# Rotated queries of two tiles on the two halves of the partitions, their score products of 64 rows side by side

### What does this kernel compute?

```python
q_nope = q[..., :MLA_NOPE]
q_rope = apply_rope(q[..., MLA_NOPE:], cos[:, :, None, :], sin[:, :, None, :])
q_lat = jnp.einsum('bshn,chn->bshc', q_nope, w_uk)
q_cat = jnp.concatenate([q_lat, q_rope], axis=-1)
k_cat = jnp.concatenate([c_kv, k_rope], axis=-1)
...
sc = jnp.einsum('bqhc,bkc->bhqk', q_blk, k_cat, preferred_element_type=jnp.float32) * MLA_SCALE
sc = jnp.where(key_pos[None, :] <= q_pos[:, None], sc, neg)
a = jax.nn.softmax(sc, axis=-1).astype(c_kv.dtype)
return jnp.einsum('bhqk,bkc->bqhc', a, c_kv)
...
def apply_rope(x, cos, sin):
    return jnp.concatenate([x1 * cos - x2 * sin, x2 * cos + x1 * sin], axis=-1)
```

### Which lines change?

The rotated queries of tiles 0 and 2 go to partitions 0 to 63, and those of tiles 1 and 3 to partitions 64 to 127; the plain columns and those with exchanged halves stand in the left and the right half of bank 6. VectorE multiplies both by a table `cs_q`, and adds the halves. The score product of a tile then has 64 rows, and the two tiles of a pair are issued one behind the other, on the two halves of the rows and into two banks, after the latent products of both. The table is made once ahead of the heads, with one product that exchanges halves and four copies.

```diff
@@ -898,6 +898,8 @@
     s.qaT = take(2, SEQ)
     s.neg = take(P)
     s.dup = take(P)
+    s.swap = take(P)
+    s.cs_q = take(2, 2 * P)
     take = workspace(g, 1, 1)
     s.ang = take(SEQ)
     s.n = take(SEQ)
@@ -914,7 +916,7 @@
         at[0] += n
         assert at[0] <= KD * (QL + KVL) + T * QL
         return v.rearrange("p (a b) -> p a b", a=shape[0]) if len(shape) == 2 else v
-    h.qlatT, h.rot, h.qnT = reuse(SEQ), reuse(SEQ), reuse(SEQ)
+    h.qlatT, h.parts, h.rot, h.qnT = reuse(SEQ), reuse(2, 2 * P), reuse(2 * P), reuse(SEQ)
     h.p = [reuse((t + 1) * P) for t in range(T)]
     h.wukT = reuse(P)
     take2 = workspace(g, 1, 1)
@@ -931,12 +933,16 @@
     return s
 
 
+HALF = 64
+
+
 def stage_mla_in(nc, g, s, a, w_in):
 
     tag = "mla_in"
     cst, mm, rs, nat = g.sem(tag + "_consts"), g.sem(tag + "_products"), g.sem(tag + "_rstd"), g.sem(tag + "_natural")
     sq, tp, tpc, tab = g.sem(tag + "_squares"), g.sem(tag + "_transposed"), g.sem(tag + "_taken"), g.sem(tag + "_table")
     kd, ang = g.sem(tag + "_key_dup"), g.sem(tag + "_angles")
+    swp, turned, halves = g.sem(tag + "_swap"), g.sem(tag + "_table_swapped"), g.sem(tag + "_query_table")
     xs, xs_out, xs_in, bias = g.sem(tag + "_row_rstd"), g.sem(tag + "_row_out"), g.sem(tag + "_row_in"), g.sem(tag + "_bias")
     rows_d = nc.dram_tensor("mla_row_rstd", [2, 2, P], F32, kind="Internal").ap()
     with nc.Block() as block:
@@ -957,6 +963,11 @@
             pool.wait_ge(cst, 2)
             pool.affine_select(out=s.neg, in_=s.neg, compare_op=ALU.is_ge, fill=NEG, base=0, pattern=[[-1, P]],
                                channel_multiplier=1).then_inc(cst, 1)
+            pool.memset(s.swap, 0.0).then_inc(swp, 1)
+            for n, base in enumerate((64, -64)):
+                pool.wait_ge(swp, 1 + n)
+                pool.affine_select(out=s.swap, in_=s.swap, compare_op=ALU.not_equal, fill=1.0, base=base,
+                                   pattern=[[-1, P]], channel_multiplier=1).then_inc(swp, 1)
             for n, base in enumerate((0, 64, -64)):
                 pool.wait_ge(cst, 3 + n)
                 pool.affine_select(out=s.dup, in_=s.dup, compare_op=ALU.not_equal, fill=1.0, base=base,
@@ -973,6 +984,9 @@
                     last = pe.matmul(g.bank[t][:, 0:QL + KVL], g.hT[:, k, t * P:(t + 1) * P], s.wn[:, k, :],
                                      start=k == 0, stop=k == KD - 1)
                 last.then_inc(mm, 1)
+            pe.wait_ge(swp, 3)
+            pe.wait_ge(tab, 1)
+            pe.matmul(g.bank[7][:, :], s.swap, s.cs, start=True, stop=True).then_inc(turned, 1)
             pe.wait_ge(kd, 2)
             pe.wait_ge(cst, 6)
             pe.matmul(g.bank[5][:, :], s.dup, s.n, start=True, stop=True).then_inc(mm, 1)
@@ -980,6 +994,8 @@
             for n in range(3):
                 for t in range(T):
                     src = s.qn[:, t, n::2] if n < 2 else s.ckv[:, t, :]
+                    if n == 1 and t == 0:
+                        pe.wait_ge(halves, 4)
                     if n == 2 and t == 0:
                         pe.wait_ge(tpc, 1)
                     last = pe.transpose(g.bank[(6, 7, 4)[n]][:, t * P:(t + 1) * P], src, g.ident[:, :])
@@ -1036,6 +1052,12 @@
             dve.wait_ge(mm, 1)
             dve.wait_ge(kd, 1)
             dve.tensor_tensor(s.n, g.bank[4][:, :], s.cs_k, ALU.mult).then_inc(kd, 1)
+            dve.wait_ge(turned, 1)
+            for side in range(2):
+                rows = slice(HALF * side, HALF * (side + 1))
+                for part in range(2):
+                    src = (s.cs if part == side else g.bank[7][:, :]).rearrange("p (b a i) -> p a b i", a=2, i=P)
+                    dve.tensor_copy(s.cs_q[rows, part, :].rearrange("p (b i) -> p b i", b=2), src[rows, side]).then_inc(halves, 1)
             dve.wait_ge(sq, 2 * T)
             dve.wait_ge(bias, 1)
             for v, n in ((s.sq, QL), (s.skv, KVL)):
@@ -1089,7 +1111,7 @@
     tag = "mla"
     w_in = h.w_in
     S = {n: g.sem(f"{tag}_{n}") for n in
-         "wuk wukT qn qnT qr rot qlat qlatT sc masked max nmax exp rinv pn pt pT_dve pT_act ol olT o oT".split()}
+         "wuk wukT qn qnT qr parts rot qlat qlatT sc masked max nmax exp rinv pn pt pT_dve pT_act ol olT o oT".split()}
     oT = g.big[:, :].rearrange("p (h s) -> p h s", h=HEADS)
     with nc.Block() as block:
         @block.sync
@@ -1117,8 +1139,14 @@
                 last.then_inc(S["qn"], 1)
                 if not is_first(it, i):
                     pe.wait_ge(S["rot"], n)
-                for k in range(2):
-                    last = pe.matmul(g.bank[6][:, :], h.wq[i][:, k, NOPE:], s.qaT[:, k, :], start=k == 0, stop=k == 1)
+                for part in range(2):
+                    frm = NOPE + ROPE * part
+                    for k in range(2):
+                        for side in range(2):
+                            tokens = s.qaT[:, k, :].rearrange("p (b a i) -> p a b i", a=2, i=P)[:, side]
+                            last = pe.matmul(g.bank[6][HALF * side:HALF * (side + 1), 2 * P * part:2 * P * (part + 1)]
+                                             .rearrange("p (b i) -> p b i", b=2),
+                                             h.wq[i][:, k, frm:frm + ROPE], tokens, start=k == 0, stop=k == 1)
                 last.then_inc(S["qr"], 1)
                 pe.wait_ge(S["wukT"], n + 1)
                 pe.wait_ge(S["qnT"], n + 1)
@@ -1131,13 +1159,17 @@
                     pe.wait_ge(S["pT_act"], n)
                 pe.wait_ge(S["qlatT"], n + 1)
                 pe.wait_ge(S["rot"], n + 1)
-                for t in range(T):
-                    keys, tok = (t + 1) * P, slice(t * P, (t + 1) * P)
-                    if t == T - 1 and not is_first(it, i):
-                        pe.wait_ge(S["olT"], n)
-                    pe.matmul(g.bank[t][:, 0:keys], h.qlatT[:, tok], s.ckvT[:, 0:keys], start=True, stop=False)
-                    pe.matmul(g.bank[t][:, 0:keys], h.rot[:, tok], s.kdup[:, 0:keys], start=False, stop=True).then_inc(S["sc"], 1)
-                    if t == 1 and not is_first(it, i):
+                for b in range(2):
+                    for t in (2 * b, 2 * b + 1):
+                        keys, tok = (t + 1) * P, slice(t * P, (t + 1) * P)
+                        if t == T - 1 and not is_first(it, i):
+                            pe.wait_ge(S["olT"], n)
+                        pe.matmul(g.bank[t][:, 0:keys], h.qlatT[:, tok], s.ckvT[:, 0:keys], start=True, stop=False)
+                    for side, t in enumerate((2 * b, 2 * b + 1)):
+                        keys, rows = (t + 1) * P, slice(HALF * side, HALF * (side + 1))
+                        pe.matmul(g.bank[t][:, 0:keys], h.rot[rows, P * b:P * (b + 1)], s.kdup[rows, 0:keys],
+                                  start=False, stop=True).then_inc(S["sc"], 1)
+                    if b == 0 and not is_first(it, i):
                         output(it, i)
 
             def output(it, i):
@@ -1194,8 +1226,13 @@
                 n = 2 * it + i
                 dve.wait_ge(S["qr"], n + 1)
                 if not is_first(it, i):
+                    dve.wait_ge(S["rot"], n)
+                dve.tensor_tensor(h.parts, g.bank[6][:, :].rearrange("p (a b) -> p a b", a=2), s.cs_q, ALU.mult)\
+                    .then_inc(S["parts"], 1)
+                dve.wait_ge(S["parts"], n + 1)
+                if not is_first(it, i):
                     dve.wait_ge(S["sc"], T * n)
-                dve.tensor_tensor(h.rot, g.bank[6][:, :], s.cs, ALU.mult).then_inc(S["rot"], 1)
+                dve.tensor_tensor(h.rot, h.parts[:, 0, :], h.parts[:, 1, :], ALU.add).then_inc(S["rot"], 1)
 
             def maxima(it, i):
                 n = 2 * it + i
```

### What does the profiler show before the change?

One profiled execution on the slowest core, in us unless ns is written; L12 is line 12 of the kernel. 1 busy time (PEld: TensorE's weight loads), 2 busy tenths in 40 slices (PEclk: granted clock), 3 DMA queues, 4 the chain that ended last, 5 costly groups with the idle time before them and its releaser, 6 DMA issues. The chain is left out here.

```text
span 2299.9 us, 44752 instructions
## 1 busy us (share of the span) xinstructions
PE 1979.4 (86%) x17308; PEld 1322.4 (57%) x17308; DVE 794.5 (35%) x2071; ACT 496.8 (22%) x1053; POOL 92.8 (4%) x126
## 2 busy tenths in 40 slices
PE   6999999999998787777778989999988777777788
PEld 4466655666546666565554445554566666666553
DVE  2444556544514422211212335561144222122123
ACT  4333233333113000000002223341120000000022
POOL 1110111110100000000001000000000000000010
PEclk8999999999999999999999999999999999999879
DMA  3413323223054999999996021104079999999930
GB/s 96 101 53 73 80 53 80 50 58 79 20 202 165 412 424 425 427 426 428 425 421 207 4 64 28 34 23 170 9 291 422 425 427 426 426 427 427 419 141 37
DMA packets 170930, 511.90 MB, mean 223 GB/s; under 512 B 60064, under 2 KB 127840, under 8 KB 137824
## 3 DMA queue, kind: packets, MB, share of 16 engines
q1 hardware_dynamic: 143776, 485.41, 54.9%
q10 hardware_dynamic: 24768, 16.94, 2.3%
q0 software_dynamic: 2304, 8.39, 1.1%
HBM read 485.86 MB, written 24.81 MB: 222 GB/s over the span
## 5 line engine op out<-in xcount | busy, mean ns | idle before, releaser
L381 PE MATMUL bank<-w_ring,big 128*32 128x128 f32 x8064 | 298.2, 306 | 152.8 <-DMA w_ring<-in_moe_w_down 151.0
L381 PEld LDWEIGHTS bank<-w_ring,big 128*32 128x32 f32 x8064 | 259.3, 121 | 208.2 <-DMA w_ring<-in_moe_w_down 135.0
L1970 PE MATMUL bank<-hT,w_ring 128*128 128x512 f32 x768 | 344.1, 599 | 0.0
L365 PE MATMUL bank<-scratch,big 128*128 128x128 f32 x1920 | 258.6, 290 | 12.4 <-DVE dest_now L304 12.4
L365 PEld LDWEIGHTS bank<-scratch,big 128*128 128x128 f32 x1920 | 235.7, 200 | 41.0 <-issue 40.6
L439 DVE TENSOR_TENSOR um<-bank,half 128x128 f32<-128x128 f32 x128 | 37.3, 291 | 590.8 <-ACT sg L477 590.2
L1970 PEld LDWEIGHTS bank<-hT,w_ring 128*128 128x128 f32 x768 | 143.0, 192 | 160.8 <-issue 160.8
L1364 PE MATMUL bank<-w_ring,big 128*128 128x512 f32 x400 | 174.1, 593 | 4.5 <-DMA w_ring<-in_gdn_w_out 3.5
L398 PE MATMUL bank<-w_ring,hTe 128*32 128x256 f32 x2016 | 135.8, 387 | 45.3 <-DVE hTe L451 45.3
L481 ACT ACTIVATE y<-bank 128x256 f32<-128x256 f32 x128 | 49.1, 383 | 448.8 <-PE bank L398 425.6
L1364 PEld LDWEIGHTS bank<-w_ring,big 128*128 128x128 f32 x400 | 75.0, 190 | 96.3 <-issue 90.7
(11 more groups left out here) (350 smaller groups left out, 2383.2 us busy)
## 6 DMA issues: line engine op xcount, KB each, us to landing
w_ring<-in_moe_w_gate_up SPq DMA_DIRECT2D x127, 2048.0 KB, 24.1
w_ring<-in_moe_w_down SPq DMA_DIRECT2D x127, 1024.0 KB, 23.7
rows_out<-y ACTq DMA_DIRECT2D x516, 32.0 KB, 6.7
w_ring<-in_gdn_w_in SPq DMA_DIRECT2D x16, 1024.0 KB, 6.4
w_ring<-in_gdn_w_in SPq DMA_DIRECT2D x16, 512.0 KB, 4.7
w_ring<-in_ple_w_gate SPq DMA_DIRECT2D x16, 512.0 KB, 14.0
w_ring<-in_mla_w_out SPq DMA_DIRECT2D x12, 512.0 KB, 7.7
w_ring<-gdn_decay_rows SPq DMA_DIRECT2D x8, 512.0 KB, 9.7
```

Source lines behind the costliest of these rows:

```text
L365: last = pe.matmul(g.bank[k // 4][:, P * (k % 4):P * (k % 4 + 1)], dealt(g.xn[:, t, :])[:, k, :], m.sel[:, t, :], start=t == 0, stop=t == ...
L381: last = pe.matmul(g.bank[2 + j][32 * q:32 * q + 32, 0:P].rearrange("p (h c) -> p h c", h=2), m.xT[side][:, k, SLOTS * e:SLOTS * (e + 1)], ...
L1970: last = pe.matmul(g.bank[PROJ[tile]][:, :], weights(tile)[:, k, :], g.hT[:, k, :], start=k == 0, stop=k == KD - 1)
```

### What were the times without the change?

| | before |
|---|---|
| median of 3 runs | 2306.14 us (2299.52 to 2314.11) |
| the profiled execution | 2302.02 us |
| its span | 2299.9 us |
| TensorE busy, whole span | 86% |
| TensorE busy, 1400 to 1500 us (attention heads) | 98.97 of 100 us |
| VectorE busy there | 59.68 of 100 us |
| ScalarE busy there | 39.91 of 100 us |
| granted TensorE clock there, share of full | 1.00 |

### Did it help?

Run time went up by 0.93%.

| | before | after |
|---|---|---|
| median | 2308.52 us (2299.52 to 2314.11, 6 runs) | 2331.93 us (2323.47 to 2333.82, 6 runs) |
| span of the profiled execution | 2299.9 us | 2332.0 us |
| mean granted TensorE clock | 0.952 | 0.930 |
| one attention head | 13.22 us | 13.64 us |
| second layer's experts, first to last gate product | 468.0 us | 479.5 us |

The ratio is 1.0093, with an interval from 1.0075 to 1.0112: the kernel became 23.4 us slower. The attention accounts for about a third of it or less.

What follows compares the result with a forecast made beforehand. The prediction took TensorE to set the pace in the heads; -4 to +10 us over sixteen heads plus one to two for the table, the gain handed back as a wait, gave 2308 us, range 2296 to 2323.

Steps and rivals of the forecast that it cites:

- the change acts in the sixteen attention heads alone: Whole kernel: only the attention heads change, where TensorE sets the pace at 13.22 us a head, 211 us in all.
- The attention's sum: All sixteen heads: gains and losses of -0.25 to +0.6 us a head, by sixteen -4 to +10 us.
- Overlap of the 64-row products: Rotated scores on TensorE: paired products overlap, 0.85 us less a head, or about 0.2 if passes wait.
- the forecast's smaller figure: Rotated scores: an overlap of about 0.2 us a head if a pass waits for the pass ahead of it.
- Queries at most +0.2 us: Rotated queries on TensorE: eight 256-column products side by side take the same time, perhaps 0.2 us more a head.
- VectorE makes TensorE wait 0.45 to 0.6 us for the turned copies: Each head: VectorE's 1.1 to 1.25 us of added delay uses up its slack, so TensorE waits 0.45 to 0.6 us.
- The late fourth tile: VectorE: third tile's scores come nearly with the fourth's; its mask and maximum no longer fit ahead, 0.7 to 0.85 us later.
- The table, one to two us: Outside the per-head sum: one to two us for the table in the whole kernel.
- The way to slower that was named: Rotated queries: 64-column products do not overlap, 1.9 us more a head, 30 us in all, about 2336 us.

### Why was the prediction wrong?

The forecast was 2308 us, within 1% of before, with a range of 2296 to 2323 us. Measured were 2331.93 us against 2308.52, ratio 1.0093 (1.0075 to 1.0112): slower, and outside the range.

**The step that failed: "the change acts in the sixteen attention heads alone".** The main cause lies outside them. The change adds 101 instructions to TensorE's program (15,614 against 15,513 in the built programs), all ahead of the second layer's expert loop. That moved the loop's body against the blocks of 256 instructions (16 KB, one packet of the instruction queue) in which the program is fetched. The place of an instruction in its block, 0 to 255, is called its slot. The body is 8 experts of 98 products and 98 weight loads each, 1568 instructions, and 44 for waits and counting. From then on each return to the loop's head fetched it anew: 43 packets of instructions in 300 us against 1, ten halts of TensorE of up to 5.8 us, half of them in the middle of an expert's products, and these experts took 479.5 us and not 468.0. This is shown from both sides. The kernel before, with nothing changed but the loop placed at slot 200 of a block, took 2319.3 us against 2307.3 (4 to 15 us more, by the interval), with 105 instruction packets like the changed kernel; placed at slot 80 it took 2310.3 us with 61, and the kernel before as it was has 60. The changed kernel with its loop at slot 80 took 2318.5 us (ratio 1.0043) with 61 packets. So about 12 us of the 23 are the place of a loop that the change never touched.

Counting from slot 80 the body's 1612 instructions end within seven blocks, and from slot 200 they reach into an eighth. The halts agree with such blocks. At slot 200 TensorE ran 26 products of the body before its second halt, which with 26 weight loads and the four instructions ahead of them are the 56 from slot 200 to the end of the block. In the changed kernel it ran seven weight loads and six products, which with the same four make 17 instructions. By this estimate its loop began at slot 239 and ended in an eighth block. In the kernel before, 101 instructions earlier, it began at slot 138 and ended in the seventh. That the eighth block is the limit fits these four places; no others were run.

The Trainium skill ("Runtime: NRT & Kernel Launch", section on instruction fetch mechanics) says that instructions come in blocks of 16 KiB, 256 instructions. The packets agree, with 1.72 MB in 105. It also says that a taken branch to a page outside the current window of two forces a fetch before execution goes on. Here the measurement differs, and it decides: at slot 80 the loop's closing branch went back over six blocks, and no packet came in 300 us. It gives TensorE room for 2048 instructions, which would hold this loop in either place; here too the measurement decides: at slot 200 it was fetched anew all the same.

**The attention's sum was right in size by luck, and made up of the wrong terms.** Forecast: between -4 and +10 us. Measured: from 13.22 to 13.64 us a head, by sixteen 6.7 us.

- Overlap of the 64-row products, 0.2 to 0.85 us less a head: the products overlap (1.06 us for the longer pair, 1.50 one behind the other), but the stretch of the scores went from 5.17 to 5.00 us only. Each of its two visits to 64 rows costs 0.36 us, and the term left this price out. That 0.17 us is close to the forecast's smaller figure is luck, as that one was to come about if a pass waited for the pass ahead of it. The Trainium skill ("TensorEngine Tiling (Array Packing)", key properties) states that changing the tiling mode drains TensorE. The trace agrees that the changes cost time, 0.73 us a head.
- Queries at most +0.2 us: the 16 passes of 64 columns did run side by side, 1.88 us against 1.71; but with 0.1 us for the change of shape on either side the queries' part alone made a head 0.37 us longer.
- VectorE makes TensorE wait 0.45 to 0.6 us for the turned copies: no. VectorE was late as forecast, 0.71 us at the fourth tile's mask and 0.42 us for the add. But TensorE's own transposes came 0.59 us later behind the key's transpose as well, and the copies began 0.64 us behind the first of them as before. The waits for the copies stayed at 4.8 us in 100, and the stretch from the latent product to the values grew from 2.25 to 2.32 us only. The late fourth tile did hand a wait on, as the forecast had it, but through ScalarE: it finishes the probabilities later, copies the queries of the next head later, and the latent product waits 0.2 us for that copy. With that copy moved ahead of ScalarE's copy of the head's output, TensorE went from the rotated queries to the latent product in 1.88 us instead of 2.08, and a head 13.49 us instead of 13.64. With the paired scores alone this wait is longer, and the stretch up to the latent product takes 2.18 us and not 1.71. By our estimate it is what makes them a loss: 13.64 us a head with it, and about 13.2 us without.
- The table, one to two us: 0.5 us (the stage ahead of the heads went from 40.1 to 40.6 us).

**The other side.** The way to slower that was named, queries that do not overlap at 2336 us, did not come about; the time came near it for another reason.

**A term that the forecast did not have.** From VectorE's last instruction to the end of the kernel it is 3.6 to 3.7 us in the three kernels without the change, wherever the loop lies, and 4.6 to 4.7 us in the five that have all or a part of it. All five have one more instruction packet in that stretch, on another queue (q14, 23 against 22). So 0.9 us belong to the change there; that they are this packet is not shown.

**What stays open.** 12.0, 6.7, 0.5 and 0.9 us make 20.1 of the 23.4 us, and the rest is within the interval (0.2% is 4 us). The profiled spans differ by 32 us, but 7 of them arise ahead of the attention, in code that the change leaves as it was. The kernel before with its loop at slots 200 and 80 entered the attention 5 and 6 us later than the kernel before as it was, too, so that this much comes without the change. Read as a whole, the attention took 218.8 us before and 226.5 after, and 219.7 and 220.2 us in those two kernels, whose attention is that of the kernel before: 6 to 8 us. With the queries' part of the change alone, and the loop at slot 80, the kernel took 13.1 us more (9 to 19 by the interval), of which the heads, the table and the end explain 7.3 us; where the rest lies is open.

### What carries over to other kernels?

A change can slow a loop that it does not touch, by moving its code: look at the count of instruction packets in the two pages, and at waits on "issue" in the middle of a burst; where a long loop is refetched, fix its place before judging the change. A product on half the rows or columns is only cheap if the visit is long: here each visit cost 0.36 us, as much as 430 columns of a pass at 0.43 us for 512, so gather all work of one shape before changing it. Where a tile's result is handed over later, follow every engine in line behind it, not only the busiest one.

### What was not expected of the hardware?

- A loop of 1612 instructions on TensorE ran without any instruction packet for 300 us in one place (slot 80), and where the change had moved it with 43 packets in 300 us (8 to 9 for each of five returns to its head), at about 12 us for the whole kernel. Its halts, 51.0 us in all, mostly took the place of waits for weights (57.5 us before, 10.0 after, in those 300 us), and so cost a quarter of their length.
- A short pair saves nothing: the pair of 128 and 256 keys took 0.63 us until the next product started (1445.58 to 1446.21), 0.02 us less than one behind the other before (0.22 + 0.43 us), while the pair of 384 and 512 keys saved 0.44 us.
